# Free bytes between operand parts and weight parts, another number in each product

### What is the reference?

```python
def squared_relu_mlp(h, w1, w2):
    return jnp.square(jax.nn.relu(h @ w1)) @ w2

def memory_xattn(h, mem_h, wq, wk, wv, wo):
    q = (h @ wq).reshape(b, s, XA_HEADS, XA_HEAD_DIM)
    k = (mem_h @ wk).reshape(b, m, XA_HEADS, XA_HEAD_DIM)
    v = (mem_h @ wv).reshape(b, m, XA_HEADS, XA_HEAD_DIM)
    ...
    return o @ wo

def _conv_ffn(h, w_up, conv_w, conv_b, w_down):
    gate, val = jnp.split(h @ w_up, 2, axis=-1)
    return (jax.nn.silu(_dwconv3(gate, conv_w, conv_b)) * val) @ w_down
```

### What does the change do?

`place_parts` takes two numbers of bytes: `before` is left free below the operand parts, which moves operand parts and weight parts together, and `between` is left free between operand parts and weight parts. A table gives every product its own pair. In `ffn_up_1` the weight parts that are read lie in the arena, so that the first number moves its operand against them.

```diff
+GAPS = {"a_w_out": (0, 32), "xa_wk_0": (32, 0), "xa_wo_0": (0, 64), "ff_w1_0": (0, 96), "ff_w2_0": (0, 128), "c_w_out": (0, 160),
+        "xa_wk_1": (64, 0), "xa_wo_1": (0, 192), "ff_w1_1": (0, 224), "ff_w2_1": (0, 256), "ffn_down_0_x": (0, 288),
+        "ffn_down_0_c": (0, 320), "mla_w_o": (0, 416), "ffn_up_1": (384, 0), "ffn_down_1_x": (0, 448)}
...
-    def place_parts(self, operand_tiles=KT, weight_tiles=2):
+    def place_parts(self, operand_tiles=KT, weight_tiles=2, before=0, between=0):
 
         scope = ExitStack()
         self.placed += 1
         views = {}
-        for name, count, width in (("operand", operand_tiles, SEQ), ("weights", weight_tiles, KT * P)):
+        for name, count, width, gap in (("operand", operand_tiles, SEQ, before), ("weights", weight_tiles, KT * P, between)):
+            if gap:
+                scope.enter_context(self.nc.sbuf_tensor(f"{name}_gap_{self.placed}", [P, gap // 4], F32))
             for part in ("rounded", "rest"):
...
-    scope, parts = k.place_parts(held, held)
+    gaps = GAPS[w["name"] + ("" if not w["name"].startswith("ffn") else "_c" if start else "_x")]
+    scope, parts = k.place_parts(held, held, *gaps)
...
-    parts_scope, parts = k.place_parts()
+    parts_scope, parts = k.place_parts(KT, 2, *GAPS[f"xa_wk_{l}"])
...
-    parts_scope, parts = k.place_parts()
+    parts_scope, parts = k.place_parts(KT, 2, *GAPS[f"ff_w1_{l}"])
...
-        parts_scope, parts = k.place_parts()
+        parts_scope, parts = k.place_parts(KT, 2, *GAPS["ffn_up_1"])
```

### What did one profiled run look like?

The page is one execution under the profiler, slowest core; times in us unless marked ns, Lnnn a source line. Parts: engine busy times, 40 slices in busy tenths (PEclk is TensorE's granted clock), DMA queues, the critical chain, the costliest instruction groups (busy, mean ns, idle before and its releaser), DMA issues. The chain is left out here.

```text
span 3501.7 us, 44766 instructions
## 1 busy us (share of the span) xinstructions
PE 3377.6 (96%) x17868; PEld 2698.1 (77%) x17868; DVE 1756.1 (50%) x3026; ACT 1256.6 (36%) x2189; POOL 223.8 (6%) x280
## 2 busy tenths in 40 slices
PE   8988999999999999999999999999999999999999
PEld 6466887888765878878887858888887847878877
DVE  6554544333334865443436666544443547754443
ACT  3222434232333854332323142311122547732222
POOL 1041011000100002010000011000000120000000
PEclk9899999999999999999999999999999999999999
DMA  4277221222311013122221111111122400012222
GB/s 171 85 291 262 109 97 66 93 106 96 114 73 49 2 37 145 49 96 96 108 85 65 49 58 49 49 72 51 68 83 73 148 36 1 1 73 96 96 96 84
DMA packets 32777, 304.54 MB, mean 87 GB/s; under 512 B 4064, under 2 KB 9184, under 8 KB 12512
## 3 DMA queue, kind: packets, MB, share of 16 engines
q1 hardware_dynamic: 32608, 302.20, 23.8%
HBM read 300.09 MB, written 2.10 MB: 86 GB/s over the span
## 5 line engine op out<-in xcount | busy, mean ns | idle before, releaser
L785 PE MATMUL psum<-operand_rounded,weights_rest 128*128 128x512 f32 (+1 forms) x1328 | 500.6, 377 | 0.3
L786 PE MATMUL psum<-operand_rounded,weights_rounded 128*128 128x512 f32 (+1 forms) x1328 | 498.5, 375 | 0.0
L787 PE MATMUL psum<-operand_rest,weights_rounded 128*128 128x512 f32 (+1 forms) x1328 | 498.4, 375 | 0.0
L714 DVE TENSOR_TENSOR weights_rest<-ring,weights_rounded 128x1024 fp32r<-128x1024 f32 x160 | 199.7, 1248 | 398.8 <-ACT operand_rounded L671 398.8
L334 PE MATMUL psum<-rounded,rounded 128*128 128x256 f32 (+1 forms) x1072 | 362.6, 338 | 3.8 <-DVE rounded L415 1.5
L335 PE MATMUL psum<-rounded,rounded 128*128 128x256 f32 (+1 forms) x1072 | 362.7, 338 | 0.0
L336 PE MATMUL psum<-h_rest,rounded 128*128 128x256 f32 (+1 forms) x1072 | 361.4, 337 | 0.0
L670 ACT ACTIVATE weights_rounded<-ring 128x1024 fp32r<-128x1024 f32 x160 | 169.2, 1058 | 433.3 <-PE psum L787 408.4
L785 PEld LDWEIGHTS psum<-operand_rounded,weights_rest 128*128 128x128 f32 x1328 | 250.5, 189 | 48.5 <-DVE weights_rest L705 3.4
L786 PEld LDWEIGHTS psum<-operand_rounded,weights_rounded 128*128 128x128 f32 x1328 | 250.4, 189 | 45.4 <-issue 0.5
L787 PEld LDWEIGHTS psum<-operand_rest,weights_rounded 128*128 128x128 f32 x1328 | 250.3, 189 | 45.0
(11 more groups left out here) (527 smaller groups left out, 6168.6 us busy)
## 6 DMA issues: line engine op xcount, KB each, us to landing
ring<-in_ff_w SPq DMA_DIRECT2D x32, 2048.0 KB, 7.9
ring<-in_w_mod SPq DMA_DIRECT2D x24, 2048.0 KB, 8.1
ring<-in_ffn_up SPq DMA_DIRECT2D x22, 2048.0 KB, 7.9
ring<-in_ffn_down SPq DMA_DIRECT2D x33, 1024.0 KB, 4.9
ring<-in_xa_wk SPq DMA_DIRECT2D x4, 2048.0 KB, 7.6
ring<-in_xa_wv SPq DMA_DIRECT2D x4, 2048.0 KB, 8.7
ring<-in_xa_wq SPq DMA_DIRECT2D x4, 2048.0 KB, 8.0
ring<-in_xa_wo SPq DMA_DIRECT2D x4, 2048.0 KB, 7.8
```

The costliest lines, as they stand in the source:

```text
L714: dve.tensor_tensor(part("weights", "rest", s, r, D), weight_rows(s, r), part("weights", "rounded", s, r, D).bitcast(F32), ALU.subtract).t ...
L785: nc.tensor.matmul(out, rest, top_in, start=first and not behind, stop=False)
L786: nc.tensor.matmul(out, top, top_in, start=False, stop=False)
L787: mm = nc.tensor.matmul(out, top, rest_in, start=False, stop=last and (not behind or m % 2 == 1))
```

### What were the times without the change?

| What | Value |
|---|---|
| median time of two runs | 3504.87 us (3503.76 to 3505.98) |
| span of the profiled execution | 3501.7 us |
| TensorE busy with matmuls | 3377.6 us, 96%, 17868 matmuls |
| TensorE busy with weight loads | 2698.1 us, 77% |
| VectorE busy | 1756.1 us, 50% |
| ScalarE busy | 1256.6 us, 36% |
| GpSimd busy | 223.8 us, 6% |
| HBM traffic | 86 GB/s over the span |

### Did it help?

Change in run time: +0.6%.

The changed kernel takes 3525.01 us (median of 2 runs, 3524.08 to 3525.94) against 3504.87 us: a ratio of 1.006 with a 95% interval of 1.0043 to 1.0077. It is slower by 20 us. The profiled execution took 3524.08 us with a span of 3522.3 us, 20.6 us more than the span before. The granted TensorE clock is nearly the same in both traces, 0.989 in the mean before and 0.988 after, and 1.00 in the first rectified product in both, which is the higher of its two levels, 2.4 GHz.

What follows compares the result with a forecast made beforehand. The prediction took TensorE, busy 96% of the span, to set the time through its matmuls' spacing. With no instruction or transfer byte changed and no pace effect from distance, the sum was 0 us: 3505 us, range 3488 to 3522.

Steps and rivals of the forecast that it cites:

- What bounds the kernel: Whole kernel: TensorE, busy 96% of the span, sets the time; only matmul spacing or a writer slow enough to be waited for matters.
- The term for the distance: Touched products: moving weight parts off a multiple of 512 bytes from operand parts brings no faster pace; 0 us.
- the attention queries: Product already 160 bytes beyond a multiple of 512: nine starts in 2.09 us, 0.232 us each, against 0.227 in a rectified product.
- the second weight part in the ring: Attention queries: their 0.005 us slower pace may as well come from this part lying in the ring.
- The distance before: Touched products: operand parts and weight parts stood a multiple of 512 bytes apart before the change, by their sizes in the code.
- The strongest way to a slower end: Three matmul groups, 6576 matmuls: the distance itself costs 0.0055 us in each, 36 us in all, to 3541 us.

### Why was the prediction wrong?

The prediction was 3505 us with a range up to 3522; the kernel took 3525.0 us. The main cause: the tensors that TensorE reads for a product have to stand at whole multiples of 256 bytes from each other for its 512-column matmuls to keep their fastest pace here, 226.7 ns from one start to the next. The change moved ten products (the two parts of `ffn_down_0` counted as one) off such a distance, to 228.9 to 234.3 ns, which made their stretches of the trace 22.1 us longer (1.4 of them at the lower clock), and put one product, `ffn_up_1`, onto it, from 233.3 to 226.7 ns, which gave 6.9 us back. With the same free bytes put below the operand parts, so that both move together, the former stayed at 227 ns and the kernel took 3501.3 us; with 256 bytes in every touched product all ran at 227 ns and it took 3498.4 us, against 3504.4 us before. The first shows that it is the distance, and not the place in the partition; the second, that a multiple of 256 bytes is enough.

Point by point:

- **What bounds the kernel.** Right: it said that TensorE sets the time and that only the spacing of its matmuls could move it. Between the two traces the spacing changed, and the writers of the parts did not (1248 and 1058 ns in both). In the changed first rectified product there are 227 steps from one start to the next in which VectorE, ScalarE and GpSimd all stood idle; they took 234.3 ns in the mean, not less than the others, so the traffic of these engines is not what slows the matmuls.
- **The term for the distance, put at 0 us ("The sum is 0 us").** This is the step that failed. It rested on the attention queries, which stand 160 bytes beyond a multiple of 512 and took 0.232 us a matmul against 0.227 elsewhere. The prediction read from this that another distance "brings no faster pace" and laid the 0.005 us to the second weight part in the ring. The runs showed a cost of 2.2 to 7.6 ns a matmul in its place, and the 0.005 us were most likely that effect itself: two products that the change moved to 160 bytes came to 233.3 ns with no weight part in the ring. No run moved the queries' own tensors, so for them it is not shown. The queries were not the only slow ones either: 1608 matmuls of 512 columns in other products of the second block, which the change leaves alone, were 231.6 to 232.6 ns apart in the kernel before, and a third of them, this group of the kernel before, was recorded at 393 ns where the like group of the rectified products had 389 (line, tiles, shape, count | busy us, mean ns | idle us):

```profile
L336 PE MATMUL psum<-h_rest,rounded 128*128 128x512 f32 x536 | 210.7, 393 | 0.0
```

- **The distance before.** The prediction said that it is a multiple of 512 bytes in the touched products. For `ffn_up_1` it is not: its weights lie at float 12288 of an arena of 18848 floats above which the operand begins, (18848 - 12288) x 4 = 26240 bytes, 128 beyond a multiple of 256. The page already had this product's matmul at 398 ns where the rectified products had 392. With that product alone moved by its 384 bytes the kernel took 3497.8 us, 7 us less than before.
- **The strongest way to a slower end.** It named the mechanism, the distance costing 0.0055 us in 6576 matmuls, 36 us, 3541 us. The size per matmul was near (2.2 to 7.6 ns where it occurred), but not all 6576 paid. By the paces, 4320 matmuls of 512 columns lost 25 us; the 1056 of `ffn_up_1` gained 7 us instead, the 528 of 256 columns in `ffn_down_0` gained too, and `ff_w2_1` with 256 bytes lost no pace. With 2.7 us from two starts at the lower clock, and somewhat shorter waits at other starts, 16.5 us came to lie in the touched products; the other 4 of the 20 us lie outside them and were not explained. This mechanism was put outside the range, which ended at 3522 us, although the one product that the prediction had measured at another distance spoke for it.

### What carries over to other kernels?

Where TensorE runs without gaps, compare start-to-start times of like matmuls between stages before calling them equal: 2 to 8 ns in 227 made 20 us, 0.6% of this kernel. Place every tensor that a chain of 512-column matmuls of this format reads at multiples of 256 bytes from the others, rounded part and rest alike; 32 bytes ahead of `weights_rest` alone, in every product that `place_parts` serves, cost 32 us here. And when one stage at a different layout is slower, price that layout as the likely cause before looking for another. By the same rule the 1608 matmuls in the second block that already stand 5 ns further apart might give some 8 us (an estimate, 1608 x 5 ns); their distances were not worked out, and no run tried it.

### What did the runs show of the hardware?

- Among the touched products one 512-column matmul of this format followed another after 226.7 ns with all distances at multiples of 256 bytes. Otherwise, by the remainder of the distance between operand parts and weight parts, it was 228.9 ns at 192, 232.4 at 128, 233.3 at 32, 64, 160 and 224, and 234.3 at 96. The granted clock was 1.00 in the first rectified product before and after. The Trainium skill, "TensorE: Matmul & The Clock Gate", section "Back-to-back issue gap", gives N / 2.4 + 2.5 ns as the isolated gap of a warm matmul, which would be an estimate of 215.8 ns for 512 columns, and about 131 ns as sustained over a stream of weight loads and matmuls; the best pace of a touched product, 226.7 ns, agrees with neither.
- The distance between what is streamed and what is loaded as weights changed the pace of the matmuls, by up to 7.6 ns. The Trainium skill, "TensorE: Matmul & The Clock Gate", section "Part 2: What happens when you issue a matmul", says that TensorE has two independent read ports, one for the streaming operand and one for the weight load. If that means that the place of one never bears on the other, these runs disagree; whether the two reads are what meets is not shown. The Trainium skill, "SBUF — State Buffer", section "SBUF: two separate sides", names the pair of ports that VectorE and GpSimd share as the only contention among the engines. The trace agrees in so far as steps with VectorE, ScalarE and GpSimd all idle were just as slow, 234.3 ns.
- A single tensor off by 32 bytes slows the whole triple, not only the matmul that reads it (228.6, 232.4 and 238.7 ns from start to start with `weights_rest` alone moved). Moving two of the four by 32 bytes did not help either: 231.6 to 233.3 ns with both rests moved, and 230.3 to 235.6 ns with `operand_rounded` and `weights_rest` moved.
- For 256 columns it was the other way round in the one touched product that has them: in the context part of `ffn_down_0`, at 320 bytes, the starts are 113.4 ns apart instead of 119.9. With 32 bytes ahead of one or two of its tensors it ran at 117.9 to 118.8 ns, and with 256 bytes between operand parts and weight parts at 119.9 again. The recorded durations were 288, 283 and 283 ns before; the first row is the kernel before, the others the changed one:

```profile
L785 PE MATMUL psum<-operand_rounded,weights_rest 128*128 128x256 f32 x176 | 50.6, 288 | 0.0
...
L792 PE MATMUL psum<-operand_rounded,weights_rest 128*128 128x256 f32 x176 | 49.6, 282 | 0.8 <-DVE operand_rest L723 0.8
...
L794 PE MATMUL psum<-operand_rest,weights_rounded 128*128 128x256 f32 x176 | 48.6, 276 | 0.0
L793 PE MATMUL psum<-operand_rounded,weights_rounded 128*128 128x256 f32 x176 | 48.6, 276 | 0.0
```

  By the pace that is a gain of 528 x 6.5 ns = 3.4 us; the part's stretch became 2.2 us shorter. That hid most of the 3.5 us that the 512-column part of `ffn_down_0` lost, so that the time of both grew by 1.3 us only. So the remainder 0 is not best for every width; why is open.
